# Four row stages in two passes over column halves, in a two-block transformer kernel

## The edit

The weight tiles of the four remaining row stages are ordered by column half: all row blocks for columns 0 to 1023, then all for 1024 to 2047. Each stage gets its own choice of PSUM banks per half. During the second pass the first half is added to x (behind the `ffn` stage: squared and gated), its squares are summed, and in two stages the first eight transposed blocks of x are made. For the second block's norms x itself is transposed, and the root of the mean square is applied when the product's PSUM slot is copied out. The two long stages split their source block once per tile, in a ring of four, twice as often as before, and begin while the last hidden block is still being made; the `mix` and `cross` sources are split straight from PSUM.

```diff
-    def row_tiles(w, nk):
+    def row_tiles(w, *orders):
+
         n0 = len(weights)
-        for kt in range(nk):
-            for half in range(2):
+        for half, order in enumerate(orders):
+            for kt in order:
                 weights.append((w[kt * P:(kt + 1) * P, half * TILE:(half + 1) * TILE], 0))
         return n0

...
     MIX_ORDER = [*range(8, 16), *range(8)]
-    N_WO = len(weights)
-    for half in range(2):
-        for kt in MIX_ORDER:
-            weights.append((a["w_out"][0][kt * P:(kt + 1) * P, half * TILE:(half + 1) * TILE], 0))
+    N_WO = row_tiles(a["w_out"][0], MIX_ORDER, MIX_ORDER)
...
+    BANKS = {"attn": ((0, 2), (4, 6)), "ffn": ((0, 6), (2, 4)), "mix": ((0, 2), (4, 6)), "cross": ((0, 2), (4, 6)), "mlp": ((0, 4), (2, 6))}
+
+    X_BANKS = {H_W2: [(0, 1), (6, 7), (2, 3), (4, 5)], H_QX: [(0, 1), (2, 3), (2, 3), (4, 5)], H_UP: [(0, 1), (2, 3), (2, 3), (4, 5)]}
+
+    X_SLOT = {"mix": 8, "cross": 12, "mlp": 8, "final": 12}
...
-        rows("y_ffn", 2)
-        rows("mix", 0)
+        rows_of_halves("y_ffn", (2, 4))
+        rows_of_halves("mix", (X_SLOT["mix"], X_SLOT["mix"] + 2))
         for m in range(MT):
             for i, n in enumerate((512, 256)):
                 G.wait_ge(*s_sqs.at("latent", m, i))
                 root(2 * m + i, 1, 1.0 / n, "latent", m, i)
-        rows("cross", 0)
-        rows("mlp", 0)
-        rows("final", 0)
+        for name in ("cross", "mlp", "final"):
+            rows_of_halves(name, (X_SLOT[name], X_SLOT[name] + 2))
...
-        def row_tile(n, kt, ms, first, last):
-            q, half = kt % 4, n % 2
+        def half_tile(name, n, half, hi, lo, ms, first, last):
             wh, wl = whi[n % SPLIT], wlo[n % SPLIT]
             for m in ms:
                 for i in range(2):
                     c, c_m = slice(i * BANK, (i + 1) * BANK), slice(m * P, (m + 1) * P)
-                    ins = products(ps[:, 4 * m + 2 * half + i, :], src_hi[q][:, c_m], src_lo[q][:, c_m], wh[:, c], wl[:, c], first, last)
+                    ins = products(ps[:, BANKS[name][half][m] + i, :], hi[:, c_m], lo[:, c_m], wh[:, c], wl[:, c], first, last)
             return ins
 
-        def row_stage(name, n0, nk):
-            for kt in range(nk - 2):
-                T.wait_ge(*s_srcl.at(name, kt))
-                for n in (n0 + 2 * kt, n0 + 2 * kt + 1):
-                    T.wait_ge(*s_lo.at(n))
-                    row_tile(n, kt, range(MT), kt == 0, False).then_inc(*s_mm.next(n))
-            ends = [(n0 + 2 * kt + half, kt) for kt in (nk - 2, nk - 1) for half in range(2)]
-            for n, kt in ends:
-                T.wait_ge(*s_srcl.at(name, kt))
-                T.wait_ge(*s_lo.at(n))
-                ins = row_tile(n, kt, (0,), False, kt == nk - 1)
+        def row_ends(name, n0, nk, parts, between=None):
+
+            ends = range(2 * nk - 4, 2 * nk)
+            for c in ends:
+                T.wait_ge(*s_lo.at(n0 + c))
+                ins = half_tile(name, n0 + c, 1, *parts(c), (0,), c == nk, c == 2 * nk - 1)
             ins.then_inc(*s_y.next(name, 0))
-            for n, kt in ends:
-                row_tile(n, kt, (1,), False, kt == nk - 1).then_inc(*s_mm.next(n))
+            if between:
+                between()
+            for c in ends:
+                half_tile(name, n0 + c, 1, *parts(c), (1,), c == nk, c == 2 * nk - 1).then_inc(*s_mm.next(n0 + c))
+
+        def ring_stage(name, n0, nk, hook):
+            parts = lambda c: (src_hi[c % 4], src_lo[c % 4])
+            for c in range(2 * nk - 4):
+                hook(c)
+                T.wait_ge(*s_srcl.at(name, c))
+                T.wait_ge(*s_lo.at(n0 + c))
+                half_tile(name, n0 + c, c // nk, *parts(c), range(MT), c % nk == 0, c % nk == nk - 1).then_inc(*s_mm.next(n0 + c))
+            for c in range(2 * nk - 4, 2 * nk):
+                T.wait_ge(*s_srcl.at(name, c))
+            row_ends(name, n0, nk, parts)
+
+        def x_transposes(i, g, m):
+            b = X_BANKS[i][g][0]
+            for k in range(4):
+                ins = T.transpose(ps[:, b + k // 2, (k % 2) * S + m * P:(k % 2) * S + (m + 1) * P], x[:, m, (4 * g + k) * P:(4 * g + k + 1) * P], ident[:, :])
+            ins.then_inc(*s_nt.next(i, g, m))
+
+        def second_blocks(i, j):
+
+            if j == 0:
+                for m in range(MT):
+                    T.wait_ge(*s_xa.at(i - 1, m, 1))
+                T.wait_ge(*s_hl.at(i, 3))
+            if j < 2:
+                for m in range(MT):
+                    x_transposes(i, 2 + j, m)
...
+        def last_hidden1(c):
+            if c == 2:
+                T.wait_ge(*s_um.at(10))
+                T.wait_ge(*s_hide.at(1, 9))
+                hidden(sg1, 4).then_inc(*s_hidt.next(1, 10))
+            if c == DFF1 // P:
+                T.wait_ge(*s_hide.at(1, 10))
+        ring_stage("ffn", N_D1, DFF1 // P, last_hidden1)
+
+
+        for m in range(MT):
+            T.wait_ge(*s_half0.at("ffn", m))
+        T.wait_ge(*s_xa.at(1, 0, 0))
+        x_transposes(H_W2, 0, 0)
+        x_transposes(H_W2, 1, 0)
+        T.wait_ge(*s_yf.at(1, 0))
+        T.wait_ge(*s_xa.at(1, 0, 1))
+        x_transposes(H_W2, 2, 0)
+        T.wait_ge(*s_xa.at(1, 1, 0))
+        x_transposes(H_W2, 0, 1)
+        x_transposes(H_W2, 1, 1)
+        T.wait_ge(*s_yf.at(1, 1))
+        T.wait_ge(*s_xa.at(1, 1, 1))
+        x_transposes(H_W2, 2, 1)
+        x_transposes(H_W2, 3, 0)
+        x_transposes(H_W2, 3, 1)
...
+        for c in range(28):
+            idx = c % 16
+            if c < 16 and c % 2 == 0:
+                T.wait_ge(*s_mixv.at(2, c // 4, c % 4 // 2))
+            T.wait_ge(*s_lo.at(N_WO2 + c))
+            half_tile("mix", N_WO2 + c, c // 16, *out2_parts(c), range(MT), idx == 0, idx == 15).then_inc(*s_mm.next(N_WO2 + c))
+            if c in (1, 5):
+                mix2_transposes(2 + c // 4)
+            if c in (21, 23):
+                for m in range(MT):
+                    T.wait_ge(*s_xa.at(2, m, 0))
+                for m in range(MT):
+                    x_transposes(H_QX, (c - 21) // 2, m)
+        row_ends("mix", N_WO2, KD, out2_parts)
...
+            second_blocks(H_QX, j)
...
+        for c in range(4):
+            if c % 2 == 0:
+                T.wait_ge(*s_oxl.at(c // 2))
+            T.wait_ge(*s_lo.at(N_OX + c))
+            half_tile("cross", N_OX + c, 0, *ox_parts(c), range(MT), c == 0, c == 3).then_inc(*s_mm.next(N_OX + c))
+
+        def first_blocks():
+            for m in range(MT):
+                T.wait_ge(*s_xa.at(3, m, 0))
+            for g in range(2):
+                for m in range(MT):
+                    x_transposes(H_UP, g, m)
+        row_ends("cross", N_OX, 4, ox_parts, first_blocks)
...
+        T.wait_ge(*s_rel.at(14))
+        T.wait_ge(*s_hide.at(2, 14))
+
+        def last_hidden2(c):
+            if c == 2:
+                T.wait_ge(*s_rsqd.at(15))
+                T.wait_ge(*s_hide.at(2, 13))
+                hidden(r2[1], 6).then_inc(*s_hidt.next(2, 15))
+            if c == DFF2 // P:
+                T.wait_ge(*s_hide.at(2, 15))
+        ring_stage("mlp", N_D2, DFF2 // P, last_hidden2)
...
-        def source(name, kt, srcT, n0):
-            if kt >= 4:
-                A.wait_ge(*s_mm.at(n0 + 2 * (kt - 4) + 1))
-            A.activation(src_hi[kt % 4][:, :], srcT[:, kt, :], ACT.Copy).then_inc(*s_srch.next(name, kt))
-
-        def row_stage(name, n0, nk, srcT, squares):
-            last = n0 + 2 * nk - 1
-            for kt in range(1, nk):
-                source(name, kt, srcT, n0)
-                for n in (n0 + 2 * kt - 2, n0 + 2 * kt - 1):
-                    ahead(min(n + 3, last))
-            if squares:
-                square_y(name, 0)
-            ahead(last + 2)
-
-        def square_y(name, m):
-            A.wait_ge(*s_y.at(name, 0) if m == 0 else s_mm.at(N_D1 + 87))
-            square(ps[:, 4 * m:4 * m + 4, :], 2 + m, junks[m][:, :].rearrange("p (b n) -> p b n", b=4), f"y_{name}", m)
+        def source(name, c, n0, srcT):
+            if c >= 4:
+                A.wait_ge(*s_mm.at(n0 + c - 4))
+            A.activation(src_hi[c % 4][:, :], srcT[:, c % (srcT.shape[1]), :], ACT.Copy).then_inc(*s_srch.next(name, c))
+
+        def x_square(i, name, m, c, junk):
+            A.wait_ge(*s_xa.at(i, m, c))
+            A.wait_ge(*s_sqs.now())
+            square(x_half(m, c), X_SLOT[name] + 2 * c + m, junk, name, m, c)
+
+        def y_square(name, m, c, n0, nk, junk):
+            A.wait_ge(*(s_mm.at(n0 + nk - 1) if c == 0 else s_y.at(name, 0) if m == 0 else s_mm.at(n0 + 2 * nk - 1)))
+            A.wait_ge(*s_sqs.now())
+            square(y_half(name, m, c), (2, 4)[c] + m, in_banks(junk), f"y_{name}", m, c)
+
+        def scaled_post(b0, dst, width, root, *name):
+            for m in range(MT):
+                A.wait_ge(*s_rsq.at(root, m))
+                ins = A.activation(dst[:, m, :], ps[:, b0 + m, 0:width], ACT.Copy, scale=sq2[:, X_SLOT[root] + m:X_SLOT[root] + m + 1])
```

(211 more changed lines are left out.)

195 lines of the change are left out of this document (70 added, 125 removed).

## The program it belongs to

```python
# first block, its end
x = x + gt_a * rmsnorm(mix @ w_out, g_post_attn)
h = rmsnorm(x, g_pre_ffn) * (1.0 + sc_f) + sh_f
f = (silu(h @ w_gate) * (h @ w_up)) @ w_down              # d_ff 5632
x = x + gt_f * rmsnorm(f, g_post_ffn)
# second block
h = rmsnorm(x, g_mix)                                     # x * rsqrt(mean(x*x) + eps) * g
q, k, v, ... = split(h @ w_in_2)                          # 5008 columns
x = x + concat([mla(...), dsa(...)]) @ w_out_2
hc = rmsnorm(x, g_cross)
x = x + cross_attention(hc, mem) @ w_o_cross              # 512 rows of w_o
hm = rmsnorm(x, g_mlp)
x = x + square(relu(hm @ w_up_2)) @ w_down_2              # d_ff 8192
return rmsnorm(x, g_final)
```

## Baseline

| | |
|---|---|
| time of the profiled execution | 2550.17 us |
| its span, first to last instruction | 2548.9 us |
| TensorE matmul busy | 2418.8 us (95%) |
| VectorE busy | 1601.9 us (63%) |
| ScalarE busy | 1180.1 us (46%) |
| mean granted TensorE clock | 0.979 |
| share of TensorE in the chain that ended last | 84% |
| DMA, mean over the span | 208 GB/s |

### Profiler output for the unedited kernel

One profiled execution on the slowest core, in us unless ns is written; L12 is line 12 of the kernel. 1 busy time (PEld: TensorE's weight loads), 2 busy tenths in 40 slices (PEclk: granted clock), 3 DMA queues, 4 the chain that ended last, 5 costly groups with the idle time before them and its releaser, 6 DMA issues.

```text
span 2548.9 us, 28178 instructions
## 1 busy us (share of the span) xinstructions
PE 2418.8 (95%) x11175; PEld 2010.0 (79%) x11175; DVE 1601.9 (63%) x1706; ACT 1180.1 (46%) x1533; POOL 64.3 (3%) x102
## 2 busy tenths in 40 slices
PE   5989999989999999999989999897899999999998
PEld 4777778878888888788868887786788888788886
DVE  7989798778876657555565666444544444455555
ACT  4454555444434444444454445445544444444443
POOL 3000110000000000000000000000000000000000
PEclk8999999989999999999999999998999999999999
DMA  9998786758775666566646554152466666555553
GB/s 347 386 381 292 282 314 232 269 201 296 264 254 173 198 190 189 169 196 192 193 135 198 170 173 148 53 196 83 149 187 184 189 184 189 177 195 193 194 192 115
DMA packets 219636, 530.23 MB, mean 208 GB/s; under 512 B 16570, under 2 KB 19008, under 8 KB 218864
## 3 DMA queue, kind: packets, MB, share of 16 engines
q1 hardware_dynamic: 218560, 526.71, 62.9%
q0 software_dynamic: 640, 0.63, 0.1%
q10 hardware_dynamic: 304, 1.09, 0.1%
HBM read 526.26 MB, written 2.10 MB: 207 GB/s over the span
## 4 chain that ended last, share of the span: by engine, by line
PE 84%; DVE 8%; DMA 3%; ACT 3%; issue 2%; POOL 1%; DVEq 0%; ACTq 0%; POOLq 0%
PE ps L549 26%; PE ps L551 26%; PE ps L550 26%; PE ps L545 2%; DVE ada_acc L1385 1%; DMA raw<-in_w_in 1%; DVE wlo L1371 1%; DVE silu_gate L1753 1%; PE ps L649 1%; PE ps L672 1%; PE ps L617 1%; DVE ada_acc L1398 1%; ACT whi L982 1%; DMA raw<-in_w_v_cross 1%; PE ps L596 1%
## 5 line engine op out<-in xcount | busy, mean ns | idle before, releaser
L982 ACT ACTIVATE whi<-raw 128x1024 fp32r<-128x1024 f32 (+1 forms) x802 | 848.3, 1058 | 1222.8 <-PE ps L551 1139.4
L1371 DVE TENSOR_TENSOR wlo<-raw,whi 128x1024 fp32r<-128x1024 f32 (+1 forms) x802 | 974.7, 1220 | 540.0 <-ACT whi L982 538.6
L549 PE MATMUL ps<-whi,h_hi 128*128 128x512 f32 (+1 forms) x2016 | 797.7, 396 | 14.3 <-DVE h_lo L1446 5.7
L551 PE MATMUL ps<-wlo,h_hi 128*128 128x512 f32 (+1 forms) x2016 | 786.9, 390 | 0.0
L550 PE MATMUL ps<-whi,h_lo 128*128 128x512 f32 (+1 forms) x2016 | 786.5, 390 | 0.0
L549 PEld LDWEIGHTS ps<-whi,h_hi 128*128 128x128 f32 x2016 | 381.1, 189 | 96.5 <-issue 6.6
L551 PEld LDWEIGHTS ps<-wlo,h_hi 128*128 128x128 f32 x2016 | 380.4, 189 | 79.3
L550 PEld LDWEIGHTS ps<-whi,h_lo 128*128 128x128 f32 x2016 | 381.0, 189 | 75.8 <-issue 0.7
L549 PE MATMUL ps<-whi,src_hi 128*128 128x512 f32 x1024 | 401.9, 392 | 9.2 <-DVE src_lo L1464 4.9
L550 PE MATMUL ps<-whi,src_lo 128*128 128x512 f32 x1024 | 400.9, 391 | 0.0
L551 PE MATMUL ps<-wlo,src_hi 128*128 128x512 f32 x1024 | 400.8, 391 | 0.0
(11 more groups left out here) (265 smaller groups left out, 1443.5 us busy)
## 6 DMA issues: line engine op xcount, KB each, us to landing
raw<-in_w_up SPq DMA_DIRECT2D x216, 512.0 KB, 3.7
raw<-in_w_down SPq DMA_DIRECT2D x216, 512.0 KB, 3.7
raw<-in_w_ada SPq DMA_DIRECT2D x192, 512.0 KB, 6.2
raw<-in_w_in SPq DMA_DIRECT2D x168, 512.0 KB, 4.6
raw<-in_w_gate SPq DMA_DIRECT2D x88, 512.0 KB, 3.8
raw<-in_w_out SPq DMA_DIRECT2D x64, 512.0 KB, 4.2
raw<-in_w_k_cross SPq DMA_DIRECT2D x8, 512.0 KB, 9.2
raw<-in_w_v_cross SPq DMA_DIRECT2D x8, 512.0 KB, 8.6
```

The lines of the kernel that those rows point to most:

```text
L549: T.matmul(dst, ah, bh, start=first, stop=False)
L551: return T.matmul(dst, ah, bl, start=False, stop=last)
L982: A.activation(whi[n % SPLIT][:, 0:size], raw[f % RAW][:, 0:size], ACT.Copy).then_inc(*s_hi.next(n))
L1371: V.tensor_tensor(wlo[n % SPLIT][:, 0:size], raw[w_fetch[n] % RAW][:, 0:size], r32(whi[n % SPLIT][:, 0:size]), ALU.subtract).then_inc(*s_l ...
```

## Expected

TensorE was taken to bound the kernel, losing time at the seams between stages. About 35 us at five seams, 4 at the mix and cross starts and 4 at the tail sum to 43 us less, 2507 us, range 2496 to 2521.

## Timing with the edit

Faster: a run takes 1.5% less time than it did.

The changed kernel takes 2512.95 us (median of 4 runs, 2510.71 to 2514.17); beside it the kernel before took 2549.7 us (4 runs). The ratio is 0.9852, 95% interval [0.9835, 0.9869]: 36.75 us less, where 43 were forecast. The profiled execution took 2510.71 us, with a span of 2509.4 us.

The account below looks back on a forecast made before the run.

Parts of the forecast that it names:

- five seams: Where the next stage waits for the last one's sums: 34 us idle plus 9 us of clock, about 35 us won.
- two smaller starts: Starts of the mix and cross row stages: should give about 4 us.
- the end: Kernel's tail: about 4 us, as the last add (2.30 us), the square and the scaling cover half the columns.
- the half that is ready a pass early: Row stages: half the output's add to x, squaring and transposing run under the second pass; no separate size given.
- the moved root: The root moves to the slot copies; no separate size given.
- the seam behind the first block's `w_down`: Seam at 1300: chain of square, gating, root, add, transpose and h only halved in width; 4 to 6 us idle left.
- three seams that "should close almost fully": Seams at 1056, 1725 and 2181: should close almost fully, about 22 us.
- the per-tile source split to keep up: VectorE spends 1.22 + 0.43 us a tile against 2.7 us of matmuls; keeps up except for a tile or two.
- The seam behind the cross stage: Seam at 1806: 2 to 3 us of idle left, as the second pass has only four tiles.
- The strongest way to the other side: Source split behind weight split makes TensorE wait each tile: 0.43 us on 216 tiles, 93 us, about 2600 us; slower 0.03.

## Afterwards

### Why the prediction was right, and where its sum was off

**The main cause.** The forecast said 43 us less because TensorE would no longer sit idle, and run at half clock, at the seams between the stages; 36.75 us less were measured. The trace shows this cause: from the last `w_up` matmul on, where the change acts, idle time between TensorE's matmuls falls from 56.5 to 29.7 us, and the matmuls there are busy 1412.4 us instead of 1423.4. These 26.8 and 11.0 us, 0.6 us at the end and 1.1 us ahead of that matmul make up the 39.5 us by which the profiled spans differ (2548.9 to 2509.4). The 1.1 us are no gain of the change: the part ahead of it ended anywhere between 1055.3 and 1059.9 us in the six profiled executions. The granted clock in the seam behind the mix stage was 0.76 before and 1.00 after.

The forecast's 43 us were about 35 at the five seams, 4 at two smaller starts and 4 at the end; in the profiled executions the stretches with these places won 35.9, 2.8 and 0.6 us. That the seams met their 35 is in part luck: they won about 6 us more than forecast, and a wait that the forecast did not have took 4.9 us of it.

**Which part of the change closes the seams.** The prediction explained it mostly by the half that is ready a pass early (the first 1024 columns added to x, squared and transposed during the second pass), with the moved root as an addition, and named nothing for the starts of the two `w_down` stages, which no early half touches. The runs turn that around. With the early half alone undone in three of the four stages the kernel took 2519.62 us, 6.7 us more than the changed kernel (7.3 by the three stretches concerned); with the transposes waiting for the root as well it took 2534.83 us, another 15.2 us (17.7 by the stretches); with only the overlapped starts of the two long stages undone it took 2525.11 us, 12.2 us more (one execution; 14.9 us by the two stretches). So the root off the chain and the overlapped starts bring most of the gain, the early half about 7 us. These sizes are not shares of the 36.75 us. The kernel with the starts undone keeps the new wait of 4.9 us, so that its two long stretches are 6.7 us longer than before the change; and with early half and root both undone the seam behind the first block's `w_down` is still 3.9 us shorter than before (14.03 against 17.97). The split between early half and root holds for this order alone: an early half with the root still on the path, where it could shorten the adds and squares, was not run. The early half can only be used for transposes because the root no longer stands between x and its transpose: a row's root needs both halves.

**The three seams that "should close almost fully" (22 us).** By the prediction's own numbers these are 3.6 + 7.0 + 4.5 us of idle time and 1.0 + 1.7 + 2.2 of clock, 20.0 us, not 22 (the 35 us at the five seams are the 43 of idle time and clock less what was left at the other two, so the slip is not in the total). They did close: at the starts of the two `w_down` stages and behind the mix stage the windows show no idle time and a clock of 1.00. The stretches won 3.2, 8.8 and 5.1 us, 17.1 in all, because of the next point.

**A wait that the sum did not have: the end of the ring.** The prediction took the per-tile source split to keep up, by throughput (1.22 + 0.43 us against 2.7 us a tile), and it does: inside the passes TensorE waits for no source. But the last four tiles of a stage are ordered by rows, and the program waited for all four source blocks ahead of the first of them, with a ring of four slots: the last block could only be made once the tile just before had freed its slot. The timeline of the changed kernel shows it, at the end of the first block's `w_down` stage (start, duration, operation; idle time before it in brackets):

```profile
1286.17 0.39 PE L571 MATMUL ps<-wlo,src_hi 128*128 128x512 f32 x1
1286.65 1.06 ACT L1073 ACTIVATE whi<-raw 128x1024 fp32r<-128x1024 f32 x1 [1.35 <-PE ps L571]
...
1287.62 0.40 ACT L1118 ACTIVATE src_hi<-hidden_T 128x256 fp32r<-128x256 f32 x1
1288.05 0.43 DVE L1585 TENSOR_TENSOR src_lo<-hidden_T,src_hi 128x256 fp32r<-128x256 f32 x1 [1.15 <-ACT src_hi L1118]
...
1288.73 0.47 PE L569 MATMUL ps<-whi,src_hi 128*128 128x512 f32 x1 [2.17 <-DVE src_lo L1585]
```

The slot comes free, ScalarE first does the weight split that stands ahead of it, then the source, then VectorE its rest: TensorE waits 2.17 us, once in each long stage. With the four waits moved to their own tiles both stretches fell by 2.4 us. This is the term that the sum lacked, about 4.9 us.

**The end, forecast at 4 us, gave 0.6.** The add, the square and the scaling did become half as wide, but a chain of stores took their place. In the changed kernel the first rows' first half is scaled by ScalarE behind the square of the last rows, and the stores go out in order, so that all four start within about 1.5 us:

```profile
2501.57 0.19 ACT L1077 ACTIVATION_READ_ACCUMULATOR out_junk<-x_res 128x1 f32 x1
2501.67 1.13 ACT L1484 ACTIVATE x_res<-x_gained,root_mean_square 128x1024 f32<-128x1024 f32 x1
...
2502.82 2.93 SPq L493 DMA_DIRECT2D out_x<-x_res  x4
...
2503.04 1.15 ACT L1484 ACTIVATE x_res<-x_gained,root_mean_square 128x1024 f32<-128x1024 f32 x1 [0.24 <-POOL root_mean_square L517]
```

The last result is there at 2504.32 and the end is at 2509.39: 5.07 us, against 2.8 before (2546.09 to 2548.9), where the first rows' stores went out while the last rows were still squared. With the first rows scaled before the last ones are squared the end took 8.86 us instead of 10.08. The Trainium skill, page "DMA: Bandwidth & Descriptors", section "Anatomy of one DMA", gives for one DMA on the GpSimd path a fixed 2.0 us and its bytes at 436 GB/s; an estimate from it for the 2.1 MB of the output, taken as one transfer, is 6.8 us, and the four stores here, on another queue, took 6.57 us from the first issue to the end (2502.82 to 2509.39).

**The seam behind the first block's `w_down`**, forecast to keep 4 to 6 us idle, kept 2.73 us, two waits for the sums of x behind square, root and gating, and won 10.85 us, of which a lower clock in the first matmuls behind it took back 0.9 (the stretch from there to the last latent product is 256.4 us against 255.5). The forecast, about 10 us by its own numbers (12.4 of idle time and 2.2 of clock, less 4 to 6), was right.

**The seam behind the cross stage**, forecast to keep 2 to 3 us and so to give about 6, won 8.0 us and kept 1.9 us, all of it waits for weight splits (1.09 and 0.61 us during the second pass, 0.22 at the seam): with four tiles to a pass the early adds stand in VectorE's order before splits that TensorE needs sooner. The chain of waits shows it:

```profile
1768.78 1.22 DVE x_res L1589
1770.00 1.14 DVE wlo L1492
1771.13 1.13 DVE x_res L1589
1772.27 1.15 DVE wlo L1492
1773.41 0.04 issue
1773.45 0.50 PE ps L569
```

That is why the early half brought next to nothing here: with it the stretch is 60.93 us and TensorE waits 1.9 us for weight splits; with the early half undone it is 61.25 us and TensorE waits 2.6 us for the add and the splits behind it.

**The two small starts**, forecast at 4 us, gave 3.7 at the mix stage and lost 0.9 ahead of the cross stage. The first stretch, from the last latent product to the first mix matmul, went from 59.3 to 55.6 us; up to the transposes of the attention's result it is the same (53.0 and 53.1 us), and behind it 16 transposes and a wait of 0.54 us stand for 32 and one of 2.59 us. No run undid this start. Ahead of the cross stage the query slot is now copied with the root in two instructions, and TensorE waits 1.36 us for it instead of 1.11. The rest is the clock: before, the granted clock was 0.50 over the last transposes of the attention weights and 0.90 over the product with the values behind them; in the changed kernel it was 0.66 and 0.69, and that product took 1.4 us longer (6.29 against 4.88 us). The copies and splits behind it took 0.7 us less.

**The strongest way to the other side**, 0.43 us of source split on every one of 216 tiles, did not come: the source split cost TensorE only the two waits of 2.17 us.

### What to carry to other kernels

Where a norm stands between two products, first take its root off the path: transpose the raw rows and scale when the next product leaves PSUM; here this was worth twice the early half, measured where the early half was already undone. When a loop with a ring of buffers ends in a reordered group, look at which slot each buffer of the group needs, since throughput inside the loop says nothing of it. And when the work ahead of the stores gets shorter, look at the order of the stores: the end is only as early as the last of them.

### What the runs showed that was not expected

The same idle time of 2.17 us at the end of the ring sometimes left the clock alone and sometimes lowered it. In the changed kernel the window around it has a clock of 1.00 over its length; in the kernel whose first half is added, squared and transposed only behind the second pass, where the wait is the same, the two windows have 0.91, and both stretches are 1.6 us longer (244.37 and 682.43 against 242.74 and 680.83):

```profile
1285.00:1304.00 19.00, 16.83 (x67) 13.37 (x66) 8.63 (x10) 6.18 (x10) 0.93 (x3) 0.91 0.36 111
2494.00:2512.00 18.00, 15.83 (x63) 12.62 (x62) 5.66 (x7) 3.88 (x6) 0.93 (x3) 0.91 0.00 1
```

Of the eight such breaks in four profiled kernels three lowered it: these two, and the second one in the kernel with the starts of the long stages undone (0.91 over 18 us). So a short break can cost nearly twice its length; what decides it was not tried. A seam that is closed no longer takes part in it: the Trainium skill, page "TensorE: Matmul & The Clock Gate", section "Loop structure matters more than you think", says that matmuls stay at the full clock when they follow back to back; the trace agrees, with a mean granted clock of 0.979 before and 0.987 after.
